# Two alternating buffers for gated columns, a later convolution and later sums of squares in a hybrid decoder trunk

**Profile.** How to read it: one execution, slowest core, us unless ns; L and a number is a source line. 1 busy time by engine, 2 the same in 40 slices (tenths; PEclk the granted TensorE clock), 3 DMA queues, 4 the chain that set the end, 5 groups by cost and what they waited for, 6 DMA issues and landing times.

```text
span 3044.4 us, 49927 instructions; the slowest of 8 cores (3021.1 to 3044.4 us)
## 1 busy us (share of the span) xinstructions
PE 2870.9 (94%) x17660; PEld 1400.1 (46%) x17660; DVE 1517.4 (50%) x2744; ACT 1028.0 (34%) x1774; POOL 232.6 (8%) x410
## 2 busy tenths in 40 slices
PE   2887999999998999999998999999999999999998
PEld 1343455544444445554443434555444444555443
DVE  1464762353357772344334767334534868334533
ACT  2544450341234450332225445122322445122221
POOL 2100010000010110000001011000000110000000
PEclk9998999999999999999999999999999999999999
DMA  9755466634433447644444455774444334333542
GB/s 201 163 118 99 88 123 130 123 73 78 75 65 77 91 92 139 122 80 77 77 96 89 78 106 98 134 127 92 74 79 88 63 67 80 70 70 67 135 83 84
DMA packets 57610, 294.51 MB, mean 97 GB/s; under 512 B 7572, under 2 KB 20884, under 8 KB 26904
## 3 DMA queue, kind: packets, MB, share of 16 engines
q0 software_dynamic: 38736, 256.89, 45.7%
q1 hardware_dynamic: 18632, 34.42, 4.0%
HBM read 498.34 MB, written 13.24 MB: 168 GB/s over the span
## 4 chain that ended last, share of the span: by engine, by line
PE 77%; DVE 6%; issue 5%; DMA 5%; ACT 3%; SPq 1%; POOL 1%; DVEq 0%; ACTq 0%; POOLq 0%
PE ps L370 73%; DMA ring<-w_d 3%; DMA stk<-a 2%; PE ps L428 2%; DVE stat L1235 1%; SPq L1362 1%; DVE tmp L928 1%; PE ps L390 1%; ACT gat L730 1%; POOL stat L1410 1%; DVE x L964 1%; ACT h L686 1%; POOL stat L1407 1%; PE ps L355 0%; DVE sq L998 0%
## 5 line engine op out<-in xcount | busy, mean ns | idle before, releaser
L370 PE MATMUL ps<-h,ring 128*128 128x512 bf16 (+1 forms) x7360 | 1409.2, 351 | 66.2 <-DVE carry_a L1033 22.6
L370 PEld LDWEIGHTS ps<-h,ring 128*128 128x128 bf16 x7360 | 659.9, 99 | 769.2 <-issue 112.2
L370 PE MATMUL ps<-fbuf,ring 128*128 128x512 bf16 (+1 forms) x5120 | 948.2, 347 | 0.0
L730 ACT ACTIVATE gat<-ps 128x512 f32<-128x512 f32 (+1 forms) x720 | 376.6, 530 | 1031.6 <-PE ps L370 1009.8
L370 PEld LDWEIGHTS ps<-fbuf,ring 128*128 128x128 bf16 x5120 | 458.4, 98 | 483.9
L964 DVE SCALAR_TENSOR_TENSOR x<-ps,mods,x 128x512 f32<-128x512 f32 x384 | 288.0, 751 | 690.0 <-PE ps L370 688.6
L1302 DVE TENSOR_TENSOR fbuf<-gat 128x512 bf16<-128x512 f32 (+1 forms) x640 | 385.4, 612 | 455.7 <-ACT gat L730 448.8
L1400 POOL DMA_DIRECT2D ring<-w_d x228 | 123.7, 543 | 2567.0 <-PE ps L370 2429.0
L660 ACT ACTIVATE gat<-x 128x512 f32<-128x512 f32 (+1 forms) x286 | 160.8, 563 | 463.6 <-DVE x L964 384.4
L370 PE MATMUL ps<-mo,ring 128*128 128x512 bf16 (+1 forms) x1280 | 244.8, 349 | 7.8 <-ACT mo L718 2.9
L686 ACT ACTIVATE h<-tmp,mods 128x512 bf16<-128x512 f32 x256 | 182.3, 718 | 145.0 <-DVE tmp L928 143.2
(11 more groups left out here) (102 smaller groups left out, 1219.9 us busy)
## 6 DMA issues: line engine op xcount, KB each, us to landing
ring<-w_d POOLq DMA_DIRECT2D x228, 1024.0 KB, 8.9
stk<-a SPq DMA_DIRECT2D x64, 135.0 KB, 10.9
y_d<-x SPq DMA_DIRECT2D x6, 1024.0 KB, 6.0
stk<-a POOLq DMA_DIRECT2D x32, 135.0 KB, 8.1
stk<-a POOLq DMA_DIRECT2D x32, 134.0 KB, 8.3
x<-x_d POOLq DMA_DIRECT2D x2, 2048.0 KB, 25.4
x<-x_d SPq DMA_DIRECT2D x2, 2048.0 KB, 15.7
stk<-a SPq DMA_DIRECT2D x16, 144.0 KB, 8.4
```

The costliest lines, as they stand in the source:

```text
L370: mm = pe.matmul(t[:, 0:n], wt[:, tile * nk + k, :], src[:, k, c0:c0 + n], start=(k == 0), stop=(k == nk - 1))
L730: act.activation(out=t[:, 0:n], in_=bank[:, 0:n], func=func).then_inc(*inc(name, *key))
```

**Timings so far.**

| what | value |
|---|---|
| median of the timed runs | 3045.03 us |
| time of the profiled execution | 3045.97 us |
| its span on the slowest core | 3044.4 us |
| spans of the 8 cores | 3021.1 to 3044.4 us |
| TensorE busy | 2870.9 us (94%) |
| VectorE busy | 1517.4 us (50%) |
| ScalarE busy | 1028.0 us (34%) |
| mean granted TensorE clock, by core | 0.982 to 0.986 of full |

**Computes.**

```python
def even_mixer(h, hist_a, hist_b, w_in, conv_a_w, conv_a_b, ln_a_g, ln_a_b, conv_b_w, w_out):
    z = h @ w_in
    a_val, a_gate, b_x, b_b, b_c = jnp.split(
        z, [D_A, 2 * D_A, 2 * D_A + D_B, 2 * D_A + 2 * D_B], axis=-1)
    a = a_val * jax.nn.sigmoid(a_gate)
    a_ext = jnp.concatenate([hist_a, a], axis=1)
    a = causal_dwconv(a_ext, conv_a_w) + conv_a_b        # 31 taps, 512 channels
    a = jax.nn.silu(layernorm(a, ln_a_g, ln_a_b))
    bx = b_c * b_x
    b_ext = jnp.concatenate([hist_b, bx], axis=1)
    b = b_b * causal_dwconv(b_ext, conv_b_w)             # 3 taps
    y = jnp.concatenate([a, b], axis=-1) @ w_out
    return y, a_ext[:, -(CONV_A - 1):], b_ext[:, -(CONV_B - 1):]
...
        x = x + g1[:, None, :] * y
        h = modulate(rmsnorm(x, norm_g[l, 1]), sh2, sc2)
        x = x + g2[:, None, :] * (jnp.square(jax.nn.relu(h @ w_ff1[l])) @ w_ff2[l])
```

**Modification.** A second buffer `a4b` for gated columns lies in memory that the output half of the short convolution uses later; segment 0 goes there, segments 1 and 2 to `a4`. The halo is copied from the end of the other buffer, and `carry_a` and its writes are gone. VectorE waits for the copies out of a buffer before it fills it again. Each part of the convolution comes one pair later (its part 3 after the first gate product of the segment behind, channel sums after the value product), and for the last segment at steps 2 to 5, with the channel sums in step 6. The sums of squares behind an output projection are owed for six products. Layer norm steps begin later on ScalarE and VectorE accordingly, the odd layers stop advancing a pending norm two tiles sooner, and the sample history is loaded ahead of the second weight slot of the first layer.

```diff
-    carry_a = place("carry_a", (4, 30), BF16)
...
+    a4b = place("a4b", (4, 608), BF16, f_off + 10240)
...
+    def gated(seg):
+
+        return a4b if seg == 0 else a4
...
-        def owe(*what):
-            owed.append((seen["products"] + lag["n"], what))
+        usual = {"n": LAG}
+
+        def owe(*what, lag=None):
+            owed.append((seen["products"] + (lag or usual["n"]), what))
...
                         if oc == 3:
-                            owe(b, 2 * l + 1, seg, 4 * g + oc, 5 + seg)
+                            owe(b, 2 * l + 1, seg, 4 * g + oc, 5 + seg, lag=6)
...
                     if j == 0 and sums is not None:
+                        conv(b, l, sums, 3)
+                    product(("av", b, l, seg, j), wt, 2 * (j % 2) + 1, h, c0, n, among=side)
+                    if j == 0 and sums is not None:
                         channel_sums(b, l, sums)
-                    product(("av", b, l, seg, j), wt, 2 * (j % 2) + 1, h, c0, n, among=side)
-                    if prev is not None:
-                        if prev == SEGS_A[b][0] and j == 0:
+                    if prev is not None and j:
+                        if prev == SEGS_A[b][0] and j == 1:
                             pe.wait_ge(*at("wconv", e))
-                        conv(b, l, prev, j)
+                        conv(b, l, prev, j - 1)
...
-                        if i == 0 and step == 0 and sums is not None:
+                        if i == 0 and step == 0:
+                            conv(b, l, sums, 3)
+                        if i == 1 and step == 0:
                             channel_sums(b, l, sums)
-                        if i == 0 and step == 5:
+                        if i == 0 and step == 6:
                             channel_sums(b, l, prev)
...
-                    if 1 <= step <= 4:
-                        conv(b, l, prev, step - 1)
+                    if 2 <= step <= 5:
+                        conv(b, l, prev, step - 2)
...
             if seg < 2:
-                dve.tensor_copy(out=a4[:, j, 0:30], in_=carry_a[:, j, :]).then_inc(*inc("halo", b, l, seg, j))
-                dve.tensor_tensor(out=a4[:, j, 30:542], in0=t[:, :], in1=s[:, :], op=ALU.mult)
+                a, before = gated(seg), gated(1 - seg)
+                if (b, seg) == (0, 0):
+                    dve.memset(a[:, j, 0:30], 0.0)
+                else:
+                    dve.tensor_copy(out=a[:, j, 0:30], in_=before[:, j, 512:542])
...
-                dve.wait_ge(*at("halo", b, l, seg, j))
-                dve.tensor_tensor(out=carry_a[:, j, :], in0=t[:, 482:512], in1=s[:, 482:512],
-                                  op=ALU.mult).then_inc(*inc("a", b, l, seg, j))
+                dve.tensor_tensor(out=a[:, j, 30:542], in0=t[:, :], in1=s[:, :], op=ALU.mult).then_inc(
+                    *inc("a", b, l, seg, j))
...
                 for j in range(4):
                     tick(early)
-                    if before and j == 0:
-                        for p in range(4):
-                            dve.wait_ge(*at("stk%d" % p, *before, p))
-                            dve.wait_ge(*at("stq%d" % p, *before, p))
+                    if j == 0 and seg == 1:
+                        stacked(*((0, l, 2) if b == 0 else (0, l, 1)))
                     glu(b, l, seg, j)
+                    if j == 0 and sums_of is not None:
+                        sums.append(layer_norm(b, l, sums_of))
                     tick(early)
...
+            stacked(b, l, 0)
...
-                    if step == 5:
+                    if step == 6:
                         sums.append(layer_norm(b, l, prev))
                     tick()
                     short_conv(b, l, j, seg)
+                    if step == 0:
+                        sums.append(layer_norm(b, l, sums_of))
                     tick()
...
-                    if ti < tiles_of(b) - 1:
+                    if ti < tiles_of(b) - 3:
                         tick()
...
-        load_until("ea", 0, 0, 1)
+        load_until("ea", 0, 0, 0)
         pool.dma_start(out=a4[:, :, 0:480], in_=sa_d[0]).then_inc(*inc("hista", 0, by=16))
+        load_until("ea", 0, 0, 1)
```

More of the change, by code:

```diff
@@ L331, in prog_pe @@
         owed = deque()
-        lag = {"n": LAG}
-        def owe(*what):
-            owed.append((seen["products"] + lag["n"], what))
+        usual = {"n": LAG}
+        def owe(*what, lag=None):
+            owed.append((seen["products"] + (lag or usual["n"]), what))
         seen = {"products": 0}
@@ L559, in ffn @@
             if (b, l) == (1, DEPTH - 1):
-                lag["n"] = 1
+                usual["n"] = 1
             for a in range(2):
@@ L702, in conv_parts, with last_parts @@
                                bias=col(C_CAB + e * 4 + p)).then_inc(*inc(what + "in", b, l, seg, p))
+        def last_parts(b, l, seg):
+            for p in range(4) if seg == 2 else (3,):
+                conv_parts(b, l, seg, p)
+            begin_sums(layer_norm(b, l, seg))
         def layer_norm(b, l, seg):
@@ L749, in even @@
                 act.wait_ge(*full(*done))
-            prev = None
+            prev, sums_of = None, None
             for seg in SEGS_A[b]:
@@ L756, in even @@
                     tick(early)
-                    if prev is not None and prev < 2:
-                        conv_parts(b, l, prev, j)
+                    if j == 0 and sums_of is not None:
+                        last_parts(b, l, sums_of)
+                    if j and prev is not None and prev < 2:
+                        conv_parts(b, l, prev, j - 1)
                     tick(early)
@@ L766, in even @@
                         tick(2)
-                if prev is not None:
-                    if prev == 2:
-                        for p in range(4):
-                            conv_parts(b, l, prev, p)
-                    begin_sums(layer_norm(b, l, prev))
                 if (b, l, seg) == (0, 0, 0):
                     finish(norms)
+                sums_of = prev
                 prev = seg
@@ L782, in even @@
                     tick()
-                    if 1 <= step <= 4:
-                        conv_parts(b, l, prev, step - 1)
+                    if step == 0:
+                        last_parts(b, l, sums_of)
+                    if 2 <= step <= 5:
+                        conv_parts(b, l, prev, step - 2)
                     if l == 0 and b == 0 and step >= 8:
@@ L811, in odd @@
                                    func=AF.Gelu_apprx_tanh).then_inc(*inc("vg", b, l, ti, g))
-                    if ti < tiles_of(b) - 1 and g:
+                    if ti < tiles_of(b) - 3 and g:
                         tick()
@@ L1078, in layer_norm, with stacked @@
                 yield True
+        def stacked(b, l, seg):
+            for p in range(4):
+                dve.wait_ge(*at("stk%d" % p, b, l, seg, p))
+                dve.wait_ge(*at("stq%d" % p, b, l, seg, p))
         def short_conv(b, l, j, seg):
@@ L1128, in even @@
                     dve.wait_ge(*at("cbpout", l - 2))
-                dve.memset(carry_a[:, :, :], 0.0)
                 dve.memset(carry_b[:, :, :], 0.0).then_inc(*inc("carry0", l))
@@ L1153, in even @@
                         tick(2)
-                if prev is not None:
-                    sums.append(layer_norm(b, l, prev))
                 if (b, l, seg) == (0, 0, 0):
                     finish(norms)
+                sums_of = prev
                 prev = seg
+            stacked(b, l, 0)
             if b == 0:
@@ L1362, in stacks @@
                 eng.dma_start(out=stk_t[p][32 * q:32 * q + 32, :, 0:m],
-                              in_=a4[32 * p:32 * p + 32, :, q * st:q * st + m]).then_inc(
+                              in_=gated(seg)[32 * p:32 * p + 32, :, q * st:q * st + m]).then_inc(
                     *inc(name % p, b, l, seg, p, by=16))
@@ L1442, in prog_pool @@
         build_taps(0)
+        load_until("ea", 0, 0, 0)
+        pool.dma_start(out=a4[:, :, 0:480], in_=sa_d[0]).then_inc(*inc("hista", 0, by=16))
         load_until("ea", 0, 0, 1)
-        pool.dma_start(out=a4[:, :, 0:480], in_=sa_d[0]).then_inc(*inc("hista", 0, by=16))
         load_x(pool, 0, 1, "x1")
```

**Predicted.** TensorE, busy 2870.9 of 3044.4 us, was taken as the bound, so only its idle time could be won: 3045 - 20 (buffer) - 10 (convolution) - 12 (squares) + 6 (output product) = 3009 us, range 2985 to 3038 us.

**Outcome.** New time over old: 0.9865, so faster.

The change makes the kernel faster by 1.35%: the ratio after to before is 0.9865, 95% interval 0.9846 to 0.9884, which is 41 us of 3044 us. The median of the runs after is 3004.68 us. Some runs on both sides, and so the median of 3171.74 us of the repeated runs of before, were lengthened by a lower clock on one die; the ratio leaves those out.

A forecast was written before the change was run, and what follows sets the result against it.

The forecast's parts named there:

- The buffers: In the even layers, a product's 22.6 us bank wait behind gating held by copies from one buffer: 20 us won.
- The later convolution: In the even layers, one pair more for copies to land cuts the convolution's 24.1 us wait: 10 us won.
- the two reasons given for losses: Even layers: channel sums at step 6 cost 6 us; copies late behind stacks freed later, in the 3060 us case.
- The loss at the end of the second halves: Output product waits for the last gated columns, channel sums coming at step 6, not 5: 3 us per even layer.
- Weights in the first layer: Before 160 us, part of the 16.2 us of copy waits won is waited again for weights (37.4 us in all).
- The sums of squares: In all layers, owing them for six products, not three, removes 12 of TensorE's 17.5 us wait for VectorE.

**Why the prediction was right on the total and wrong on one of its parts.**

**The total.** Forecast were 3009 us and a range of 2985 to 3038 us; measured were 3004.68 us and a ratio of 0.9865, where 3009 us is 0.988. The direction and the size hold, partly by luck. Summed up were 20 us for the second buffer, 10 less 6 us for the later convolution and 12 us for the sums of squares, 36 us; in steps they brought 22, 2 and 17 us, 41 us, and two of these rest on terms that the sum had wrong or left out, as told below.

**What made the kernel faster.** The main cause is the second gated buffer together with the longer lag of the sums of squares. With the second buffer alone the kernel took 3020.96 us, 22 us less than before (ratio 0.9927), and with the lag alone 3029.21 us, 15 us less (0.9951). With everything but the lag it took 3018.46 us (0.9920). In steps, taken in this order, the 41 us are 22 us for the buffers, 2 us for the later convolution and the side edits on top of them (the history load ahead of a weight slot, and the pending norm of the odd layers advanced less far), and 17 us for the lag.

**The buffers: right.** The prediction counted 20 of the 22.6 us that a product waited for its bank, behind the gating that waited for the copies. They went, and the convolution's wait for the copies did not grow in exchange (24.1 us before, 24.0 us with the buffers alone). The trace of before held one thing that was not read: 22.6 us is the slowest core's, and the others had 6.4 to 14.5 us, 11.7 us in the mean of all. That the kernel gained 22 us all the same is in part luck: the mean span of the cores fell by 17.1 us, of which the wait explains 11.7 us and the clock, which the sum did not count (see below), up to 7 us. The cores also end closer together, which helps a metric that is the slowest core: 12.2 to 17.2 us apart with the buffers alone, 14.2 to 29.4 us in the runs of the kernel before made beside it.

**The later convolution: the step that failed.** Each part of the convolution comes one pair of products later. The prediction took that time for the copies to land as a gain of its own, 10 us, less 6 us for the output product at the end of the second halves. As a part by itself it is a loss: with the later convolution and one buffer the kernel took 3061.9 us, 19 us more than before (ratio 1.0061), because a stack is then freed one pair later, the copies into it go out later, and VectorE, which may not refill the one buffer before they have landed, held TensorE back by 52.7 us. With the second buffer in place it nets 2 us, near the 4 us forecast only because two larger effects cancel. The first halves of the two even layers do win more than forecast, 9.6 and 8.0 us (241.9 to 232.3 and 152.6 to 144.6 us), but the second half of layer 0 loses 10.7 us (131.3 to 142.0 us). Neither of the two reasons given for losses, the channel sums in step 6 and copies late behind stacks freed later, explains that one. The convolution part that waits for the copies had also, by its place in TensorE's order, kept a conditioning product behind it, and with that product the release of a weight slot. Moved behind the next pair, it lets the product run at once, two weight loads go out 5.0 and 7.3 us after the first copy in place of 8.4 us and more, and the slowest copy takes 22.4 to 24.1 us to land in place of 7.5 to 15.1 us. With that one conditioning product put back behind the first convolution part, the slowest landing was 9.3 to 15.4 us and the stage 128.4 us in place of 140.8 us; the kernel as a whole took 3004.2 us, which is not told apart from its 3004.68 us. The Trainium skill, "DMA: Bandwidth & Descriptors", section "Queues, rings and completion order", says that each DMA engine alternates between the queue rows that have work, a packet at a time; the longer landings under weight loads agree with copies that have to share the engines.

**The loss at the end of the second halves: right in kind.** Forecast were 3 us in each even layer, since channel sums come in step 6 of eight. The second half of layer 2 is longer by 2.9 us with everything but the lag than with the buffers alone (126.6 to 129.5 us). The wait is not where it was forecast, though: the output products wait 2.0 us for banks that the late layer norm's subtraction has still to read, and the one for the gated columns, which was forecast, went only from 1.4 to 1.6 us. In layer 0 the same 2.0 us stand among the waits, but with the conditioning product put back that stage was shorter (128.4 us) than with the buffers alone (131.3 us).

**Weights in the first layer: right in kind, from a wrong reading.** Forecast was that part of what the copies lose before 160 us is waited for again, since the conditioning products wait 37.4 us for weights there. 35.1 us of these lie before 60 us, ahead of the first copy, and 0.4 us between 60 and 160 us. In that stretch, between the buffers alone and everything but the lag, the mean wait for the copies fell from 15.5 to 5.9 us and the conditioning products' wait for weights rose from 0.1 to 3.0 us: a third of the gain is waited for again. The larger growth of the products' wait for weights over the whole kernel (6.7 to 16.4 us on the slowest cores) is another thing: before 60 us its mean went from 6.2 to 11.5 us, and with the two side edits undone it was 7.1 us. Of the two, only the history load ahead of the second weight slot acts there.

**The sums of squares: undersized.** Forecast were 12 of 17.5 us; their wait fell to 1.8 us, alone and in the whole, and the kernel by 15 to 17 us. None of the 13 waits was longer than 2.2 us, and a product takes 1.78 us; three products more cover nearly all of that.

**Not in the sum: the clock.** The sum took idle time alone. Of the 46.4 us between the two slowest cores 34.2 us are idle time and 12.2 us are TensorE's busy time, for the same 17660 matmuls. A stretch of before, core 7, in windows (start and end, us, then busy time and instructions of PE, PEld, DVE, ACT and POOL, granted clock, DMA share, GB/s), shows where that comes from:

```profile
260.00:282.00 22.00, 19.02 (x148) 8.59 (x150) 6.70 (x16) 9.15 (x16) 5.83 (x11) 0.94 0.77 147
282.00:295.50 13.50, 0.91 (x21) 0.26 (x10) 1.11 (x5) 0.00 (x0) 0.20 (x1) 0.67 0.74 158
295.50:301.00 5.50, 5.50 (x15) 2.01 (x16) 3.59 (x9) 3.69 (x6) 0.00 (x0) 0.56 0.00 0
301.00:310.00 9.00, 9.00 (x90) 3.64 (x89) 4.00 (x11) 2.97 (x5) 1.84 (x4) 1.00 0.18 21
```

**What to carry to other kernels.**

When a wait is removed by moving work later in one engine's order, list everything that stood behind that wait and thereby released a buffer: here a conditioning product and the weight slot behind it held two large loads back until half or more of the small copies had landed, and 10.7 us were lost when they no longer did. Test whether two edits of one pipeline add up or depend on each other: more distance between producer and consumer pays only when there is a buffer to hold it. Look at the granted clock behind a long wait of TensorE, which can cost more than its length (12.6 us of waiting were followed by 5.5 us at 0.56). And read a wait on all cores, and in the stretch that an argument is about: here the same wait was 6.4 us on one core and 22.6 us on another, and a total of 37.4 us had only 0.4 us in the stretch for which it was cited.

**What the runs showed of the hardware.**

Of sixteen copies of 134 to 135 KB the slowest landed after 7.5 to 15.1 us when two loads of 1024 KB followed 8.4 to 11.5 and 11.9 to 15.5 us behind the first copy, after 9.3 to 15.4 us when they followed at 9.2 and 9.8 us, and after 22.4 to 24.1 us when they followed at 5.0 and 7.3 us. The DMA share from 260 to 280 us was 1.03 on the slowest core in the last case (0.91 to 1.04 over the cores), and 0.59 to 0.98 in the first.

The clock also falls where TensorE does not idle. With the conditioning product moved, cores 4 and 5 show the same stretch; core 4, then core 5, in windows as above:

```profile
1040.00:1046.00 6.00, 6.00 (x25) 2.49 (x24) 5.70 (x9) 4.14 (x8) 0.00 (x0) 0.82 0.00 0
```

```profile
1040.00:1046.00 6.00, 6.00 (x25) 2.50 (x24) 4.39 (x8) 2.54 (x5) 0.00 (x0) 0.82 0.34 71
```

Both are busy throughout and granted 0.82, while core 0 has 1.00 in the same microseconds. Such stretches add up to 55 us on each of cores 4 and 5 and 27 us on each of cores 6 and 7, none on cores 0 to 3; at 0.82 the 55 us cost about 10 us by an estimate from these figures, where core 4 ended 16 us behind core 0. Core 5 had the same 55 us and ended only 3 us behind core 0, so the stretches alone do not settle where a core ends. The Trainium skill, "TensorE: Matmul & The Clock Gate", section "Seeing it yourself", tells of a limiter that takes a whole die to 81.2% of the clock. The granted figure agrees; here the two pairs of cores of that die had it at different times and for different lengths. The only other kernel with such stretches is the one with the side edits undone (36 to 38 us on each of cores 4 to 7); these two were measured on another chip than the four kernels with parts of the change, so nothing here ties the stretches to the kernel. They can hide in the slowest core's time part of a gain of 15 us on the other die.
